# Queries and keys projected with the weights held, and rotated by crosswise products on VectorE

## The chip, the core and the metric

The kernel runs on one core of a Trainium2 chip. The metric is the time of one execution on the device in microseconds (us). The core has TensorE (PE, matrix products into PSUM), VectorE (DVE), ScalarE (ACT), GpSimd (POOL) and SyncE (SP, which here only issues transfers); each follows its own list of instructions, and they wait for each other by semaphores.

## The reference

An encoder layer for two requests of 512 tokens with 1024 features: a token mixer (retention and dilated attention side by side, gated, projected) and a mixture of 16 experts. What the change touches is the rotation of queries and keys in the mixer:

```python
def rotate(x, inv_freq):
    ang = pos[:, None] * inv_freq[None, :]
    x1, x2 = jnp.split(x, 2, axis=-1)
    return jnp.concatenate([x1 * cos(ang) - x2 * sin(ang), x2 * cos(ang) + x1 * sin(ang)], axis=-1)

proj = h @ w_in                                   # h: (512, 1024)
q = rotate(rq.reshape(B, T, 4, 128), ret_inv)     # retention: 4 heads of 128
qa = rotate(aq.reshape(B, T, 24, 64), att_inv)    # attention: 3 groups of 8 heads of 64
```

Keys are rotated in the same way. Attention runs in three groups with dilations 1, 4 and 16, and a softmax joins the groups; retention weighs the products of queries and keys with powers of a decay per head and direction.

## The kernel before

**Precision.** Products are made in three passes: each operand is split into a rounded part (hi, by ACT) and the rest (lo, by DVE or POOL), and hi x hi, hi x lo and lo x hi are summed in PSUM. So each unit of weights is loaded by SP into `w_raw` (two slots), rounded into `w_hi` and its rest written into `w_lo`, in three pieces (`W`, PIECES).

**Stages.** The two requests go through the mixer one after the other (`for b in range(NB)`). Each has an opening (an attention projection, woven into the normalisation of its tokens), then a loop of three turns, each a retention stage (`head_schedule`) and an attention stage (`attention_schedule`), then a fourth retention stage, the columns of the output projections and a closing. One attention stage projects two heads of 64 of each of the three groups; a retention stage one head. So the kernel has eight retention and eight attention projections, two of the latter in openings. The experts follow at the end.

**Words.** Every engine walks the same list of words and does its own part of each. `P u i` projects token tile i (128 tokens) with unit u; `R` turns a rotated tile; `S i` makes attention scores of a tile of queries; `I` joins the softmax statistics; `T`, `U` transpose the probabilities; `V` is their product with the values; `G` makes decays and the retention's gate; `K j` makes retention scores, `h`, `l`, `v`, `w` split them and the values, `O i` is their product and `A` transposes the result. The order of the words is each engine's order of instructions.

**Queries and keys before.** In a tile of the projection (L972 to L991) the hidden states are the held operand and the weights move: 24 matmuls, 384 columns wide in attention (128 columns each of queries, keys and values of one group), 256 in retention. Tokens come out on the partitions. DVE multiplies 256 columns by the cosine and, in two instructions, the halves by the sine with sign (`rotate`, L1946 to L1961), POOL adds the two (`add_rotation`, L789), PE turns the sum by two transposes (`R`, L1056 to L1073), and ACT, with DVE for operands that are split, copies it out of PSUM to `qk_t` or `rqk_hi` and `rqk_lo` (L1480 to L1502, L2004 to L2021). ACT copies the tile's values to `v_a` (L1467). `R` of a tile comes one tile later.

**Banks.** `ps_proj` has two banks, used in turn. PE waits for `s_proj_free` of the tile two before (L979). In attention ACT frees a bank with the values' copy, in retention DVE frees it after its rotation (L2213 to L2216).

**Loads.** SP's queue is in order: `load_retention` (L647) loads the retention's queries and keys, then moves the first group's values through memory so that they come shifted (`shift_values`, L632), then the values and gates in two halves; `load_attention` (L659) loads one unit for each group, with 12 KB in a row for each partition. A load waits until the rest of the unit that used the slot has been written.

Of the kernel before, what the change touches and what calls it, by code (L numbers as in the profile page):

```python
# [60 lines left out]
PER_HEAD = {"w": 6, "piece": 18, "proj": 20, "first": 1, "pair": 4, "turned": 4, "tr": 22, "sc": 12, "out": 6, "turn": 16, "rope": 16, "ret": 1,  # L61
            "score": 4, "step": 8, "link": 10, "cut": 1, "swap": 1}
PER_COL = {"w": 4, "piece": 5, "half": 1, "proj": 4 * COLS, "mix": COLS, "hi": COLS}
PER_BATCH = {"proj": 120, "mix": 8, "lo": 12}

HEAD_TILES = 80
# [60 lines left out]
def head_schedule():  # L127

    order = "P S0 P P S1 P S2 P P S3 P P I P P T0 U0 P T1 U1 P T2 U2"
    tiles = [(u, i) for u in range(3) for i in range(NT)]
    out, behind = [], [("R", NG - 1, NT - 1)]
    for word in order.split():
        if word != "P":
            out.append((word[0], *map(int, word[1:])))
            continue
        u, i = tiles.pop(0)
        out.append(("P", u, i))  # L140
        if i < len(PIECES):
            out.append(("W", i))
        if behind:
            out.append(behind.pop(0))
        if u == 0:
            behind.append(("R", None, i))
    assert not tiles and not behind
    return out


def attention_schedule(tail):

    extra = {0: (("T", 3),), 1: (("U", 3),), 2: (("V",), ("G",)), 3: (("K", 0), ("K", 1)),
             4: (("h", 0), ("K", 2), ("K", 3), ("l", 0)), 5: (("h", 1), ("v",), ("l", 1), ("w",)),
             7: (("O", 0), ("O", 1)), 8: (("O", 2), ("O", 3)),
             10: (("A", 0),), 11: (("A", 1),)} if tail else {}
    out, behind = [], []
    for n in range(NG * NT):  # L160
        g, i = divmod(n, NT)
        out.append(("P", g, i))
        if i < len(PIECES):
            out.append(("W", i))
        out.extend(extra.get(n, ()))
        if behind:
            out.append(behind.pop(0))
        behind.append(("R", g, i))
    return out


def opening_schedule(follows):

    words = attention_schedule(False)
    if not follows:
        first = [("Z", WARM_START), ("X", 0), ("F", 0), ("H", 0), ("Z", WARM_FIRST), ("F", 1), ("Q", 0, 0),  # L180
                 ("X", 1), ("F", 2), ("H", 1),
                 ("X", 2), ("X", 3), ("P", 0, 0), ("Q", 0, 1), ("H", 2), ("W", 0), ("P", 0, 1), ("R", 0, 0),
                 ("Q", 0, 2), ("H", 3), ("W", 1), ("P", 0, 2), ("R", 0, 1), ("W", 2), ("P", 0, 3), ("R", 0, 2)]
        return first + words[words.index(("P", 1, 0)):]
    first = [("H", 0), ("Y", 3), ("L", 1), ("Q", 0, 0), ("M", 3), ("H", 1), ("P", 0, 0), ("W", 0), ("N", 2),
             ("Q", 0, 1), ("L", 2), ("H", 2), ("P", 0, 1), ("N", 3), ("Q", 0, 2), ("R", 0, 0), ("W", 1),
             ("L", 3), ("H", 3), ("P", 0, 2), ("W", 2), ("R", 0, 1), ("E", 0), ("E", 1), ("P", 0, 3), ("R", 0, 2)]
    behind = {(1, 0): (("E", 2), ("E", 3)), (1, 1): (("B", 0),), (1, 2): (("B", 1),), (1, 3): (("B", 2),),
              (2, 0): (("B", 3),)}
    for word in words[words.index(("P", 1, 0)):]:  # L190
        first.append(word)
        if word[0] == "R":
            first.extend(behind.pop(word[1:], ()) if word[1] > 0 else ())
    return first
# [36 lines left out]
def hybrid_encoder(nc, x, w_a, w_b, w_c, w_ca, w_d, w_router, gain_c, gain_rows, decays, norm_final,  # L231
# [3 lines left out]
    with ctx:  # L235
# [15 lines left out]
        rope_r, _, _ = put("rope_r", [P, NT, 2, RDK // 2], F32)  # L251
        rope_a, _, _ = put("rope_a", [P, RES, 2, DH // 2], F32)
        mask0, _, _ = put("mask0", [P, 7 * P], BF16)
        mask12, _, _ = put("mask12", [P, 2 * P], BF16)
        dist, _, _ = put("dist", [P, 2, 7 * P], F16)
# [61 lines left out]
        v_a = [put(f"v_a{g}", [P, RES, P], F32)[0] for g in range(NG)]  # L317
        near, near_at, _ = put("near", [P, NT, 2, 2 * P], F32)
        prob_at = near_at + 6144
        far_at = near_at + 8192  # L320
        wide, _, _ = put("wide", [P, NT, 2, 2 * P], F32, at=far_at)
        v_shifted, _, _ = put("v_shifted", [P, SHIFTED, P], F32, at=prob_at + 19968)
        cursor[0] = prob_at + 24576
# [5 lines left out]
        rot1 = [put(f"rot1_{i}", [P, 256], F32)[0] for i in range(2)]  # L329
        rot2 = [put(f"rot2_{i}", [P, 256], F32)[0] for i in range(2)]  # L330
        cursor[0] += 256
# [13 lines left out]
        sd, _, sd_size = put("sd", [P, NT, T], F32, at=prob_at + 8192)  # L345
        decay, _, _ = put("decay", [P, 7 * P], F32, at=prob_at + 8192 + sd_size)

        sd_hi, _, _ = put("sd_hi", [P, NT, T], F32R, at=prob_at)
        sd_lo, _, _ = put("sd_lo", [P, NT, T], F32R, at=prob_at + 8192)
# [8 lines left out]
        assert cursor[0] == prob_at + 8192  # L358
# [16 lines left out]
        aff, _, _ = put("aff", [P, NT, NE], F32, at=prob_at + 8192 + 2 * 4 * KC * T)  # L375
# [192 lines left out]
        def natural(i):  # L568
            return slice(i * P, (i + 1) * P)
# [2042 lines left out]
```

## Time and profile before

| what | us |
|---|---|
| median of 3 runs (lowest to highest) | 2442.28 (2441.58 to 2443.16) |
| the profiled execution, its own time | 2441.73 |
| its span | 2439.9 |
| loop turn: retention stage, 180.20 to 222.64 | 42.44 |
| loop turn: attention stage, 113.56 to 180.20 | 66.64 |
| both openings, loops, columns and closings, up to about | 1340 |

The profile is of one execution. Each row of it gives a line of the code, an engine, an operation with its tiles, a count and a duration. Matmuls overlap each other, so their rows give more than the time from one start to the next; the chain of waits shows how much time a run of them takes. Granted clock of PE: 0.996 of full speed over the whole execution.

### The profile page before, as it was taken

Reading aid. Unit: us, or ns where it says so; the run is one execution under the profiler, and the core shown is the slowest. Engines: PE = TensorE matmul, PEld = TensorE weight load, DVE = VectorE, ACT = ScalarE, POOL = GpSimd, SP = SyncE. Lnnn points to the kernel's source line nnn. Section 1 sums busy time; section 2 is a strip of 40 time slices with the busy share of each in tenths; the row PEclk is TensorE's granted clock in tenths of the full one; section 3 lists DMA queues with packets and bytes.
Section 4 is the critical chain, followed back from the end, with each engine's and each line's share of the span. In section 5 each row is a group of like instructions: output and inputs, shape, how many; then the busy total and the mean of one; then the engine's idle time right before and its main releaser. Section 6 shows DMA issues by size and latency. Waiting matters only on the chain.

```text
span 2439.9 us, 36720 instructions
## 1 busy us (share of the span) xinstructions
PE 2412.3 (99%) x12864; PEld 2083.9 (85%) x12864; DVE 1623.7 (67%) x2119; ACT 1371.8 (56%) x1673; POOL 333.9 (14%) x287
## 2 busy tenths in 40 slices
PE   8999999999999999999998999999999999999998
PEld 7998989888898999988886888888888888888886
DVE  5455544544544554445345888888888888888897
ACT  4434444533434444345232777777777777777776
POOL 1313222100023223230002000000000000000000
PEclk9999999999999999999999999999999999999999
DMA  5212121224522212122236999999999999999998
GB/s 188 96 64 95 51 90 64 78 86 151 211 65 96 73 69 98 47 86 73 100 138 226 401 390 386 382 380 389 393 389 384 385 383 386 381 384 387 384 385 307
DMA packets 142321, 556.36 MB, mean 228 GB/s; under 512 B 10032, under 2 KB 17840, under 8 KB 134320
## 3 DMA queue, kind: packets, MB, share of 16 engines
q1 hardware_dynamic: 135200, 529.80, 57.2%
q0 software_dynamic: 7056, 25.69, 3.5%
q8 instruction: 40, 0.66, 0.1%
q14 instruction: 25, 0.20, 0.0%
HBM read 532.39 MB, written 23.07 MB: 228 GB/s over the span
## 4 chain that ended last, share of the span: by engine, by line
PE 96%; DVE 2%; ACT 1%; issue 1%; POOL 0%; DMA 0%; DVEq 0%; POOLq 0%; ACTq 0%; SPq 0%
PE bank L1327 43%; PE bank L987 20%; PE bank L1032 13%; PE bank L964 6%; PE bank L1007 4%; PE bank L1048 3%; PE bank L1160 2%; PE bank L1373 2%; PE bank L1141 1%; PE bank L1084 1%; PE bank L1121 1%; PE bank L1088 1%; PE bank L1127 1%; PE bank L1218 1%; POOL w_lo L803 0%
## 5 line engine op out<-in xcount | busy, mean ns | idle before, releaser
L2391 DVE TENSOR_TENSOR m_lo<-m_raw,m_hi 128x2048 fp32r<-128x2048 f32 x380 | 867.5, 2291 | 120.9 <-ACT m_hi L1787 117.5
L1787 ACT ACTIVATE m_hi<-m_raw 128x2048 fp32r<-128x2048 f32 x382 | 733.6, 1921 | 259.8 <-PE bank L1327 256.6
L987 PE MATMUL bank<-w_hi,h_hi 128*128 128x384 f32 (+1 forms) x1024 | 341.5, 333 | 1.7 <-DVE h_lo L2232 0.9
L987 PE MATMUL bank<-w_hi,h_lo 128*128 128x384 f32 (+1 forms) x1024 | 330.0, 322 | 0.0
L987 PE MATMUL bank<-w_lo,h_hi 128*128 128x384 f32 (+1 forms) x1024 | 329.4, 322 | 0.0
L1327 PE MATMUL bank<-m_hi,xs_hi 128*128 128x512 f32 x1032 | 321.0, 392 | 0.0
L1327 PE MATMUL bank<-m_hi,xs_lo 128*128 128x512 f32 x1032 | 317.9, 389 | 0.0
L1327 PE MATMUL bank<-m_lo,xs_hi 128*128 128x512 f32 x1032 | 317.8, 389 | 0.0
L1924 DVE TENSOR_TENSOR w_lo<-w_raw,w_hi 128x1152 fp32r<-128x1152 f32 (+4 forms) x110 | 140.9, 1282 | 212.3 <-ACT w_hi L1447 212.3
L1327 PEld LDWEIGHTS bank<-m_lo,xs_hi 128*128 128x128 f32 x1032 | 193.7, 188 | 40.5
L1327 PEld LDWEIGHTS bank<-m_hi,xs_lo 128*128 128x128 f32 x1032 | 193.7, 188 | 40.4
L1327 PEld LDWEIGHTS bank<-m_hi,xs_hi 128*128 128x128 f32 x1032 | 191.4, 188 | 38.2 <-DVE xs_lo L2413 0.2
L987 PEld LDWEIGHTS bank<-w_hi,h_hi 128*128 128x128 f32 x1024 | 193.1, 189 | 5.7 <-DVE h_lo L2232 1.7
L987 PEld LDWEIGHTS bank<-w_lo,h_hi 128*128 128x128 f32 x1024 | 193.5, 189 | 0.0
L987 PEld LDWEIGHTS bank<-w_hi,h_lo 128*128 128x128 f32 x1024 | 193.0, 189 | 0.0
L1447 ACT ACTIVATE w_hi<-w_raw 128x768 fp32r<-128x768 f32 (+4 forms) x182 | 180.2, 994 | 12.0 <-PE bank L1032 11.8
L1467 ACT ACTIVATE v_a<-bank 128x128 f32<-128x128 f32 x96 | 26.7, 278 | 277.6 <-DVE rot L1960 277.6
L792 POOL TENSOR_TENSOR rot<-rot,rot 128x256 f32<-128x256 f32 x128 | 94.4, 737 | 524.9 <-DVE rot L1960 524.9
L803 POOL TENSOR_TENSOR w_lo<-w_raw,w_hi 128x768 fp32r<-128x768 f32 (+2 forms) x72 | 142.8, 1996 | 106.1 <-ACT w_hi L1447 106.1
L1327 PE MATMUL bank<-m_hi,hid_hi 128*128 128x512 f32 x496 | 154.2, 392 | 0.0
L1327 PE MATMUL bank<-m_lo,hid_hi 128*128 128x512 f32 x496 | 152.7, 389 | 0.0
L1327 PE MATMUL bank<-m_hi,hid_lo 128*128 128x512 f32 x496 | 152.7, 389 | 0.0
(275 smaller groups left out, 3769.1 us busy)
## 6 DMA issues: line engine op xcount, KB each, us to landing
m_raw<-in_w_exp_gate SPq DMA_DIRECT2D x128, 1024.0 KB, 8.8
m_raw<-in_w_exp_up SPq DMA_DIRECT2D x128, 1024.0 KB, 7.6
m_raw<-in_w_exp_down SPq DMA_DIRECT2D x128, 1024.0 KB, 7.3
w_raw<-in_w_b SPq DMA_DIRECT2D x22, 1536.0 KB, 6.7
w_raw<-in_w_a SPq DMA_DIRECT2D x24, 1024.0 KB, 5.2
w_raw<-in_w_c SPq DMA_DIRECT2D x24, 1024.0 KB, 4.8
w_raw<-in_w_d SPq DMA_DIRECT2D x8, 1024.0 KB, 6.1
xt<-in_x SPq DMA_DIRECT2D x8, 512.0 KB, 8.3
```

What stands on the lines that cost most here:

```text
L792: pool.tensor_tensor(rot1[turn.slot][:, :], rot1[turn.slot][:, :], rot2[turn.slot][:, :], ALU.add).then_inc(s_rope, 1)
L803: ins = pool.tensor_tensor(w_lo[w.slot][:, cols], w_raw[w.slot][:, cols], w_hi[w.slot][:, cols].bitcast(F32), ALU.subtract)
L964: last = pe.matmul(sums, a[:, k, natural(i)], v[:, c, :, :], start=k == n == 0, stop=k == KC - 1 and n == 2)
L987: last = pe.matmul(ps_proj[:, proj.slot, 0:cols], a[:, c, tokens], v[:, c, :], start=c == n == 0, stop=c == chunks - 1 and n == 2)
L1007: last = pe.matmul(ps_proj[:, proj.slot, :], a[:, c, natural(i)], v, start=c == n == 0, stop=c == KC - 1 and n == 2)
L1032: last = pe.matmul(ps_proj[:, tile.slot, :], v[:, c, natural(cc)], a[:, c, :], start=c == n == 0, stop=c == chunks - 1 and n == 2)
L1048: last = pe.transpose(ps_tr[0:cols, tr.slot, rows * j:rows * (j + 1)], a, ident[0:rows, 0:rows])
L1327: mm = pe.matmul(ps[:, half, :], a[:, chunk + k, :], v[:, k, 512 * half:512 * (half + 1)], start=first and k == n == 0, stop=last and k == ...
L1447: act.activation(w_hi[w.slot][:, cols], w_raw[w.slot][:, cols], ACT.Copy)\
L1787: act.activation(m_hi[slot.slot][:, :, :], m_raw[raw.slot][:, :, :], ACT.Copy)\
L1924: ins = dve.tensor_tensor(w_lo[w.slot][:, cols], w_raw[w.slot][:, cols], w_hi[w.slot][:, cols].bitcast(F32), ALU.subtract)
L2391: dve.tensor_tensor(m_lo[slot.slot][:, :, :], m_raw[raw.slot][:, :, :], m_hi[slot.slot][:, :, :].bitcast(F32), ALU.subtract)\
```

## The change

Queries and keys are projected the other way round. A word `J u g` holds the weights of 128 columns (two heads of group g; u is 0 for queries, 1 for keys; in retention `J 0` is queries and `J 1` keys) and lets all 512 tokens move, so features come out on the partitions, turned already. DVE writes, for each block of 32 partitions (64 in retention), the product of the partner block with the signed sine to the block's own partitions of `crossed`, and then the product with the cosine to `rot`; with this it frees the bank. POOL adds the two, and for groups 1 and 2 writes the sum to `qk_t`, for the first group and retention back to `rot`, from where ACT and DVE take hi and lo (`R`). PE's transposes for `R` go. The third unit of attention is the values of all groups (`P 2 i`), which ACT copies 384 columns at a time to one tile `v_a`.

The tables of angles become [features, cosine or sine, 512 tokens]; that of retention shares its place with other tiles and is loaded once for each request. Units of attention now mix the three groups: each is loaded by three transfers (`load_pair`) in runs of 128 columns, 512 bytes. `shift_values` moves behind the load of the first half of values and gates and waits for all value tiles. One table of signed distances replaces the two for the decay.

The order of the words changes, and with it the place of everything between the projections. Retention: before `P S0 P P S1 P S2 P P S3 P P I P P T0 U0 P T1 U1 P T2 U2`, after `J S0 J S1 P S2 P S3 P P I P P T0 U0 P R0 T1 U1 P R1 T2 U2`. In attention the splits `W` of the next unit come at the start of a unit of J in one go (behind `u`) in place of one behind each tile.

```diff
+def turned_schedule(extra):
+    out, behind = [], []
+    for n in range(2 * NG):
+        u, g = divmod(n, NG)
+        if g == 0:
+            out += [("u",), ("W", 0), ("W", 1), ("W", 2)]
+        out.append(("J", u, g))
+        out.extend(extra.get(n, ()))
+        if behind:
+            out.append(behind.pop(0))
+        if g == 0:
+            behind.append(("R", u, 0))
+    return out
+def attention_schedule():
+    extra = {0: (("T", 3), ("U", 3)), 1: (("V",), ("G", 2)), 2: (("K", 0), ("K", 1)),
+             3: (("h", 0), ("K", 2), ("K", 3), ("l", 0)), 4: (("h", 1), ("v",), ("l", 1), ("w",)),
+             6: (("O", 0), ("O", 1)), 7: (("O", 2), ("O", 3)), 9: (("A", 0), ("A", 1))}
+    out = turned_schedule(extra)
+    for i in range(NT):
+        out.append(("P", 2, i))
...
+            def load_pair(h, u):
+                sp.wait_ge(s_wlo[w.slot], START + w.lap)
+                for g in range(NG):
+                    sp.dma_start(by_group(w_raw[w.slot][:, :])[:, g, :, :],
+                                 w_b[h, g].rearrange("p (c n) -> p c n", c=KC)[:, :, natural(u)])\
+                        .then_inc(s_wraw[w.slot], 16)
+                w.k += 1
...
+            def add_rotation(u, g, opening=0):
...
+                tile_read(pool, proj)
+                pool.tensor_tensor(rotated(u, g, turn), rot[turn.slot][:, :], crossed[turn.slot][:, :],
+                                   ALU.add).then_inc(s_rope, 1)
...
+            def project_pair(wh, wl):
+                pe.wait_ge(s_proj_free[proj.slot], START + proj.lap)
+                for c in range(KC):
+                    for n, (v, a) in enumerate(((wh, h_hi), (wl, h_hi), (wh, h_lo))):
+                        last = pe.matmul(ps_proj[:, proj.slot, :], v[:, c, :], a[:, c, :],
+                                         start=c == n == 0, stop=c == KC - 1 and n == 2)
+                last.then_inc(s_proj, 1)
...
-                        transposes([rot1[rope.slot][:, 0:P], rot1[rope.slot][:, P:2 * P]])
...
+            def rotate(u, i):
...
+                width = DH // 2 if u is not None else RDK // 2
+                for at in range(0, P, width):
+                    dst, src = slice(at, at + width), slice(at ^ width, (at ^ width) + width)
+                    dve.tensor_tensor(crossed[turn.slot][dst, :], ps_proj[src, proj.slot, :], table[src, 1, :], ALU.mult)
+                dve.tensor_tensor(rot[turn.slot][:, :], ps_proj[:, proj.slot, :], table[:, 0, :], ALU.mult)\
+                    .then_inc(s_proj_free[proj.slot], 1)
```

## Rows read from the trace of the kernel before

**Rows 1.** The page, part 1: busy time of engines, share of span, instructions.

```profile
PE 2412.3 (99%) x12864; PEld 2083.9 (85%) x12864; DVE 1623.7 (67%) x2119; ACT 1371.8 (56%) x1673; POOL 333.9 (14%) x287
```

**Rows 2.** The page, part 4: the chain that ended last, by line.

```profile
PE bank L1327 43%; PE bank L987 20%; PE bank L1032 13%; PE bank L964 6%; PE bank L1007 4%; PE bank L1048 3%; PE bank L1160 2%; PE bank L1373 2%; PE bank L1141 1%; PE bank L1084 1%; PE bank L1121 1%; PE bank L1088 1%; PE bank L1127 1%; PE bank L1218 1%; POOL w_lo L803 0%
```

**Rows 3.** Waits of PE: who waited for whom, total us, times, longest.

```profile
PE bank L964 <- POOL w_lo L803: 1.7, 8, 0.2
```

**Rows 4.** Busy time by stretch: length, engines' busy us (instructions), PEclk, DMA share, GB/s.

```profile
113.56:180.20 66.64, 66.64 (x453) 65.32 (x452) 34.98 (x78) 23.88 (x52) 8.12 (x11) 1.00 0.22 72
180.20:222.64 42.44, 42.22 (x285) 36.62 (x284) 20.23 (x83) 22.25 (x57) 21.88 (x14) 1.00 0.24 90
```

**Rows 5.** The chain in order of time, first turns of the loop: start, us, what.

```profile
129.15 1.75 PE bank L1127 x32
...
250.52 1.38 PE bank L1141 x6
...
256.52 4.20 PE bank L987 x24
...
260.93 4.17 PE bank L987 x24
...
289.52 2.88 PE bank L987 x24
292.40 0.22 PE bank L1048 x2
```

**Rows 6.** The chain in order of time, column stage of the second request.

```profile
1138.43 121.08 PE bank L1032 x534
```

**Rows 7.** Groups by line and shape on PE: count, busy us, mean ns, idle before.

```profile
L1048 PE MATMUL bank<-ident,rot 128*128 128x128 f32 x192 | 36.9, 274 | 0.6 <-DVE h_lo L2232 0.6
```

**Rows 8.** Groups by line and shape on POOL.

```profile
L803 POOL TENSOR_TENSOR w_lo<-w_raw,w_hi 128x512 fp32r<-128x512 f32 x18 | 23.2, 1290 | 24.6 <-ACT w_hi L1447 24.6
```

**Rows 9.** Groups by line and shape on DVE.

```profile
L1924 DVE TENSOR_TENSOR w_lo<-w_raw,w_hi 128x1152 fp32r<-128x1152 f32 x32 | 43.5, 1358 | 43.7 <-ACT w_hi L1447 43.7
...
L2052 DVE COPY wide<-bank 128x512 f32<-128x512 f32 x32 | 22.1, 691 | 52.4 <-PE bank L1048 52.4
...
L2111 DVE TENSOR_TENSOR sd_lo<-sd,sd_hi 128x1024 fp32r<-128x1024 f32 x12 | 14.6, 1217 | 0.0
...
L2059 DVE COPY att_t<-bank 64x512 f32 x12 | 8.3, 688 | 5.2 <-PE bank L1127 5.0
...
L2190 DVE COPY aff_pad<-bank 16x64 f32<-16x64 f32 x16 | 4.2, 261 | 0.7 <-PE bank L1048 0.5
```

**Rows 10.** DVE in order of time, attention stage: start, us, instruction, count, idle before.

```profile
131.04 1.41 DVE L2059 COPY att_t<-bank 64x512 f32 x2 [0.87 <-PE bank L1127]
...
139.42 1.28 DVE L2079 SCALAR_TENSOR_TENSOR sd<-bank,decay 128x512 f32<-128x512 f32 x2
140.61 0.28 DVE L2014 TENSOR_TENSOR q_lo<-bank,qk_t 128x128 fp32r<-128x128 f32 x1
```

**Rows 11.** ACT in order of time, the same stage.

```profile
136.86 1.06 ACT L1536 ACTIVATE v_g<-v_g 128x1024 f32<-128x1024 f32 x1
```

**Rows 12.** DMA issues by line: engine, count, KB each, median us until landing.

```profile
w_raw<-in_w_b SPq DMA_DIRECT2D x22, 1536.0 KB, 6.7
...
v_shifted<-v_kept SPq DMA_DIRECT2D x32, 112.0 KB, 2.7
```

**Rows 13.** DMA queue from 168.0 to 171.0: packets, MB, share of 16 engines.

```profile
q1 hardware_dynamic: 819, 0.39, 45.0%
```

**Rows 14.** POOL in order of time, end of a retention stage.

```profile
207.65 1.28 POOL L803 TENSOR_TENSOR w_lo<-w_raw,w_hi 128x512 fp32r<-128x512 f32 x1 [2.89 <-ACT w_hi L1447]
```

**Rows 15.** SP's issues in order of time, at the start.

```profile
2.14 0.90 SPq L673 DMA_DIRECT2D w_raw<-in_w_b  x2
```

**Rows 16.** POOL in order of time, 213 to 218: one split, then it with the next.

```profile
213.91 4.02 POOL L803 TENSOR_TENSOR w_lo<-w_raw,w_hi 128x1152 fp32r<-128x1152 f32 x1 [4.98 <-ACT w_hi L1447]
...
213.91 6.66 POOL L803 TENSOR_TENSOR w_lo<-w_raw,w_hi 128x1152 fp32r<-128x1152 f32 x2 [4.98 <-ACT w_hi L1447]
```

More of the change, by code:

```diff
@@ L60 @@
 HALVES = ((0, 4), (4, 8))
[L61 to L66, printed above, removed]
+PER_HEAD = {"w": 6, "piece": 18, "proj": 16, "first": 1, "pair": 2, "turned": 2, "tr": 10, "sc": 12, "out": 6, "turn": 8, "ret": 1,
+            "score": 4, "step": 8, "link": 10, "cut": 1, "swap": 1, "raw0": 2 * NG + 1, "raw1": NG + 2}
+PER_COL = {"w": 4, "raw0": 2, "raw1": 2, "piece": 5, "half": 1, "proj": 4 * COLS, "mix": COLS, "hi": COLS}
+PER_BATCH = {"proj": 104, "mix": 8, "lo": 12}
+PAIR_TILES = 2 * NG + NT
+HEAD_TILES = 64
 GATES_DONE = HEAD_TILES + (4 * (D // NC) - 2) * COLS
@@ L167, in attention_schedule @@
             out.append(behind.pop(0))
-        behind.append(("R", g, i))
+        if g == 0:
[8 more added lines that the diff above has]
+        out.append(("P", 2, i))
+        if i < len(PIECES):
+            out.append(("W", i))
+        out.extend(extra.get(2 * NG + i, ()))
@@ L672, in load_first_unit @@
                 last = part == len(OPENING) - 1
-                sp.dma_start(w_raw[w.slot][:, NBC * lo:NBC * hi], w_b[0, 0][:, NBC * lo:NBC * hi])\
-                    .then_inc(s_wraw[w.slot] if last else s_wpart[part], 16)
+                for g in range(NG):
+                    sp.dma_start(by_group(w_raw[w.slot][:, :])[:, g, lo:hi, :],
+                                 w_b[0, g].rearrange("p (c n) -> p c n", c=KC)[:, lo:hi, natural(2)])\
+                        .then_inc(s_wraw[w.slot] if last else s_wpart[part], 16)
                 if last:
@@ L945, in _ @@
         def _(pe):
-            t = some("w", "proj", "tr", "sc", "out", "rope", "ret", "step", "half", "turned", "cut", "swap")
+            t = some("w", "proj", "tr", "sc", "out", "turn", "ret", "step", "half", "turned", "pair", "cut", "swap")
             w, proj, tr, sc, outs = t["w"], t["proj"], t["tr"], t["sc"], t["out"]
@@ L985, in project @@
                             unit_ready()
-                    for n, (a, v) in enumerate(((hi, wh), (hi, wl), (lo, wh))):
-                        last = pe.matmul(ps_proj[:, proj.slot, 0:cols], a[:, c, tokens], v[:, c, :],
-                                         start=c == n == 0, stop=c == chunks - 1 and n == 2)
+                    for n, (a, v) in enumerate(((h_hi, wh), (h_hi, wl), (h_lo, wh))):
+                        last = pe.matmul(ps_proj[:, proj.slot, 0:NBC], a[:, c, tokens], v[:, :, c, :],
+                                         start=c == n == 0, stop=c == KC - 1 and n == 2)
                 if end is None:
@@ L1077, in attention_step @@
                     if i == 0:
[L1079 removed]
+                        pe.wait_ge(s_pair_lo, t["pair"].n())
+                        pe.wait_ge(s_rope, scored[0])
                     all_read(pe, s_sc_free, sc)
@@ L1435, in _, with loaded @@
         def _(act):
-            t = some("w", "proj", "tr", "sc", "out", "turn", "ret", "score", "mix", "hi", "first", "turned", "swap")
+            t = some("w", "proj", "tr", "sc", "out", "turn", "ret", "score", "mix", "hi", "first", "turned", "swap",
+                     "raw0", "raw1")
             w, proj, tr, sc, outs = t["w"], t["proj"], t["tr"], t["sc"], t["out"]
-            began = [0]
+            began, spun = [0], {}
+            def loaded(transfers):
+                raw = t[("raw0", "raw1")[w.slot]]
+                raw.k += transfers
+                act.wait_ge(s_wraw[w.slot], 16 * raw.n())
             def split_unit(size, part=None):
@@ L1640, in run @@
                             sizes.pop(0)
+                    elif what == "u":
+                        began[0] = proj.n()
+                    elif what == "J":
+                        turn = t["turn"]
+                        spun[None if kind == "head" else arg[0], arg[1]] = (turn.slot, turn.n(1))
+                        turn.k += 1
+                        proj.k += 1
                     elif what == "P":
```

417 lines of the change are left out of this document (194 added, 223 removed).

## The prediction

> **What bounds the kernel now.** I read the page first, from its top: TensorE (PE) is busy for 99% of the span [rows 1], and the chain that ended last lies on PE nearly from end to end; among its lines L987, where queries, keys and values are projected, has 20%, and L1048, where most transposes are issued, 3% [rows 2]. Then the waits of PE: the only one that recurs in the mixer is that of L964 for GpSimd's split of the weights, 0.2 us in each of the eight heads [rows 3]. Last the table by stage: one turn of the loop over heads is a retention stage of 42.4 us and an attention stage of 66.6 us, PE is busy in all but 0.2 us of it, at the full clock (PEclk 1.00, that is 2.4 GHz), while VectorE (DVE) is busy for about half [rows 4]. So in the mixer the sum of PE's instructions sets the time. Whoever takes instructions from PE gains their issue time, until another engine's chain gets longer than PE's. The expert stage, from 1340 us on, isn't touched, so all that follows is about the first 1300 us.
>
> **What PE loses and gains.** A pair of turning transposes stands behind every projected tile and takes 0.22 us in the chain; tile and pair repeat every 4.41 us (256.52 to 260.93), and 24 matmuls of 384 columns alone are 4.17 us [rows 5]. The new J items are 24 matmuls with the weights held and 512 tokens moving. That form is there already: the column stage issues 534 such matmuls in 121.08 us, 0.2267 us each, so a J is 5.44 us [rows 6]. Attention: before 12 x 4.41 = 52.9 us; after 6 x 5.44 + 4 x 4.17 = 49.3 us, a gain of 3.6 us. Retention: before 4 x (2.88 + 0.22) = 12.4 us [rows 5]; after 2 x 5.44 = 10.9 us, a gain of 1.5 us. The columns are the same before and after; what goes is the transposes and the fixed part of fewer matmuls. The groups by line count 192 transposes of rotated tiles in attention [rows 7], two for each of 12 tiles in eight stages; retention has two for each of 4 tiles in eight stages. Eight times 3.6 + 1.5 is 41 us.
>
> **What the other engines get.** ACT loses the evacuations of the transposed tiles and copies values in 4 wide pieces instead of 12; it is no bound before and gets lighter. GpSimd adds 8 tiles of 512 columns a turn in place of 16 of 256; its split of 512 columns, the same kind of instruction, takes 1.29 us [rows 8], so this is some 10 us of a turn, about as much as before. DVE gets heavier. Three products for 128 tokens go, one of 256 columns and two of 128; a J has four crosswise products of 32 partitions x 512 and one of 128 x 512. No row has 32 partitions x 512. A copy of 64 partitions x 512 takes 688 ns and one of 128 x 512 takes 691 ns [rows 9], so I take 0.69 us for any of them: columns count, not partitions. Below that a price can't lie, as the columns pass one behind the other in both rows; above it may be double (a rival, below).
>
> How closely do they follow each other? Two products that start at the same partition take 1.19 us until the third instruction starts (139.42 to 140.61), 0.60 us each. The two copies that start at partition 0 and at 64 take 1.41 us together, so the second starts 0.72 us after the first: nothing overlaps [rows 10]. Crosswise products change their starting partition each time, so they are nearest to the second row, and I take 0.72 us for them and 0.60 us behind the last: 4 x 0.72 + 0.6 = 3.5 us for a J of attention, 2.0 us for one of retention. If they overlapped after all it would be 3.0 us.
>
> The Trainium skill, "VectorE: DVE Perf Modes", section "Two Vector instructions with no wait between them", says that a Vector instruction that starts in another quadrant of 32 partitions than the last one is held until all before it have finished. The pair at 0 and 64 agrees; by the rule the sum is the one above, without it each rotation would be 0.5 us shorter.
>
> **Where DVE gets onto the path.** The slack must be looked for in the attention stage of the loop, as the two banks for projections couple the engines: the n-th tile needs the bank of the tile two before it, which DVE frees at the end of its rotation. Start the count where the products with the values end on PE (129.15 + 1.75 = 130.90 [rows 5]). After that DVE computes the decay exponents and ACT the exponentials and the gate, which ends at 137.92 (136.86 + 1.06), 7.0 us later [rows 11]. In the new order the rounding of the first queries, R(0,0), stands on ACT behind this gate and on DVE ahead of the rotation of J(0,2). So DVE's chain runs: 7.0; R(0,0) on ACT and DVE 0.6 + 0.7; rotation of J(0,2) 3.5; two score tiles 1.2 [rows 10]; three splits of the next weights 3.4 (two of 1152 columns at 1.28, one of 768 at 0.88, by the 1358 ns of the first and the 80 ns by which such instructions overlap [rows 9]); rotation of J(1,0) 3.5; two more score tiles 1.2; the rest of one half of the decayed scores 1.2 [rows 9]; rotation of J(1,1) 3.5: 25.8 us, and with 0.4 us of handovers 26.2 us until the bank for the first value tile is free. PE needs for the same stretch four J, 21.8 us, and four score tiles at 1.38 us for two, 2.8 us [rows 5]: 24.6 us. So PE waits about 1.6 us in a turn, in two or three places: ahead of J(1,2) and of the first value tile, perhaps a little ahead of the third score tile. There are six such turns: 10 us. What stands on DVE behind the waiting R(0,0) is the rotation of J(0,2), and for that PE waits two tiles later. In the two openings there is neither gate nor decay between, and DVE's chain fits.
>
> In the retention stage nothing new ends last. The second half of the values waits for GpSimd's last split, which waits for the exponentials of S3. In the new order S3, two half tiles and I stand ahead of it as before, so the whole group moves up, and the 0.2 us stays [rows 3].
>
> **Loads.** The weights come in runs of 512 bytes (128 columns of one group), 3072 runs for a unit. Nearest rows: the shifted values, also runs of 512 bytes, land 2.7 us after their issue, against 6.7 us for a unit now [rows 12]; in the 3 us of their transfer 819 packets take 45% of 16 engines [rows 13], 26 ns each, so a unit is 5 us of all engines. If the queue's own pace in that window (3 us for 819) were the limit, it would be 11 us. The tightest unit, the keys, is issued when GpSimd has finished its last split of the stage (207.65 + 1.28 = 208.93 [rows 14]), and ACT asks for it at the start of attention, 222.64 [rows 4]: 13.7 us. Both ends plus some 2 us of latency fit, so I cost it at nothing; what lies over 14 us would delay ACT's splits, the copies behind them, and from about 3 us more PE. The values' shift moves behind the load of the first half of values and gates and delays only the second half, which is needed some 16 us into the stage. At the start the first unit has nine transfers in place of three, and an issue costs SP 0.45 us [rows 15]: tokens come up to 2.8 us later on the queue. ACT takes them one by one and the rotations of the first tiles have gone from DVE, so I take 1 us of loss (bounds: 0.7 us gained to 2.8 us lost).
>
> **The sum.** The profiled execution took 2441.73 us, 1.8 us more than its span and 0.5 us below the median of the runs. 2441.7 - 41 + 10 + 1 = 2411.7; I forecast 2412 us. From no wait (3.0 us a rotation) to 1 us more in every turn and loss at the start it is 2401 to 2420.
>
> **Rivals.** (1) The rotations overlap, or handovers are shorter, and DVE keeps up: 2400 to 2403 us. For it: the margin is 1.6 us in 26. (2) GpSimd and DVE hold each other up. A GpSimd split of 1152 columns took 4.02 us, the next of the same size 6.66 - 4.02 = 2.64 us [rows 16]; the first ran while DVE scaled the probabilities. Longer additions now lie beside DVE's subtractions of two SBUF tiles; three lie in the chain above, and at up to 1.3 us for each of two of them a turn loses up to 2.6 us more: 6 x 2.6 = 16 us, 2428 us. Against it: before, an addition seldom meets such a subtraction, so no row shows DVE held. The Trainium skill, "SBUF — State Buffer", section "SBUF: two separate sides", says that a Vector instruction with two SBUF inputs and a GpSimd instruction that reads SBUF exclude each other; by that this rival would come in full. (3) Slower: a crosswise product of 32 partitions out of PSUM to other partitions runs at half rate, 1.4 us. Twelve of them lie in the chain of a turn: 12 x 0.7 = 8.4 us on top of 1.6 us, six times 10 us = 60 us, 2461 us, with some more in the openings. The gain is gone from a price of about 1.15 us ((41 / 6 - 1.6) / 12 = 0.44 us more). Against it: the 64-row copy costs what the 128-row one does; the one copy to other partitions among the rows, 16 x 64 in 0.26 us, is too short to tell [rows 9]. (4) The loads of short runs land 5 us too late in each turn: 30 us back, about 2440 us, no change.
>
> **How the numbers follow.** Forecast with its own bounds (2404 to 2420) 0.55; DVE keeps up 0.15; GpSimd against DVE (2420 to 2432) 0.17; slower 0.07; late loads 0.06, of which most is no change. A measurement of this kernel can tell some 0.2% (5 us) from no change. Faster 0.88, same 0.05, slower 0.07. The range that leaves out no more than 2 in 10 is 2399 to 2430.
>
> **What would show it.** In the profile after: no transposes of rotated tiles; J items at 0.227 us a matmul; a turn of about 105.8 us in place of 109.3; PE waiting in total 8 to 12 us for DVE's rotation, all of it in the attention stage; crosswise products of 0.69 us whose starts stand 0.72 us apart; units landing in under 12 us. PE without such waits would say (1), DVE's subtractions longer than their 1358 ns rival (2), crosswise products of over 1.1 us rival (3), ACT waiting for w_raw rival (4).

## The result and the profile after

The changed kernel takes 2428.97 us (2428.32 to 2429.49), the kernel before 2441.58 us beside it: a ratio of 0.9947, 95% interval 0.9932 to 0.9962. That is 12.6 us less, where the forecast was 29.6 us less. The profiled execution took 2428.97 us, span 2427.1 us, so the steps of the sum can be held against it directly: 30.0 us were forecast between the two profiled executions, 12.8 us came.

The page of the changed kernel, first line of part 1 and the chain by engine. Before, PE was busy for 99% of the span [rows 1] and the chain lay on it nearly throughout [rows 2].

```profile
PE 2382.1 (98%) x11840; PEld 1981.7 (82%) x11840; DVE 1739.6 (72%) x1961; ACT 1341.7 (55%) x1481; POOL 329.0 (14%) x223
...
PE 86%; DVE 7%; issue 4%; ACT 2%; POOL 0%; DMA 0%; DVEq 0%; ACTq 0%; POOLq 0%; SPq 0%
```

PE has lost 30.2 us of busy time, but 14% of the chain now lies elsewhere. PE's waits in the mixer (waiter, releaser: us in all, times, longest) say where; before there was only the first, with 1.7 us [rows 3]:

```profile
PE bank L985 <- POOL w_lo L828: 8.5, 8, 1.1
...
PE bank L1078 <- DVE wide L2086: 3.8, 6, 0.6
...
PE bank L1006 <- DVE rot L1987: 3.6, 12, 0.4
PE bank L1017 <- DVE rot L1987: 3.3, 6, 0.6
...
PE bank L1157 <- DVE sd L2113: 1.0, 6, 0.2
```

One turn of the loop by stage, retention and then attention (length, busy us of PE, PEld, DVE, ACT, POOL with instructions, PEclk, DMA share, GB/s). It answers to [rows 4]:

```profile
174.60:217.31 42.71, 40.99 (x229) 32.92 (x228) 22.86 (x74) 21.39 (x52) 20.28 (x11) 1.00 0.42 115
217.31:283.22 65.91, 64.58 (x383) 56.53 (x382) 46.44 (x67) 21.22 (x34) 9.28 (x6) 1.00 0.19 56
```

A turn is 108.62 us, where it was 109.33 from score tile to score tile. The two windows of [rows 4] add up to less, as that of the retention stage begins 0.24 us behind its first matmul (179.96). Begun there, it is:

```profile
179.95:222.64 42.69, 42.47 (x287) 36.87 (x286) 20.48 (x84) 22.25 (x57) 21.88 (x14) 1.00 0.25 92
```

So the attention stage is 0.7 us shorter, and the retention stage is not shorter at all: PE is busy in it for 1.5 us less and idle for 1.5 us more.

The groups of VectorE (count, busy us, mean ns, idle before). The crosswise products cost what was forecast; the three groups under them take longer than their size asks for (before, `stats` had 245 ns and `v_lo` 1218 ns; a subtraction of 128 x 512 takes 690 ns where nothing holds it). Two of the means mix cases: `rqk_lo` takes 2.02 us at each R0 of the six turns, 1.47 us at R0 of the fourth heads and 0.69 us at every R1, and `stats` takes 1.1 us once in each of the eight heads:

```profile
L1986 DVE TENSOR_TENSOR crossed<-bank,rope_a 32x512 f32<-32x512 f32 x192 | 131.9, 687 | 31.4 <-PE bank L1017 22.5 <-issue 3.8 <-DVE k_lo L2052 1.4
L1986 DVE TENSOR_TENSOR crossed<-bank,rope_r 64x512 f32<-64x512 f32 x32 | 22.0, 688 | 52.3 <-PE bank L1017 52.0
L2038 DVE TENSOR_TENSOR rqk_lo<-rot,rqk_hi 128x512 fp32r<-128x512 f32 x16 | 20.6, 1289 | 34.6 <-ACT rqk_hi L1522 34.6
L2149 DVE TENSOR_TENSOR v_lo<-v_g,v_hi 128x1024 fp32r<-128x1024 f32 x6 | 13.9, 2319 | 0.0
L2076 DVE TENSOR_SCALAR stats<-top 128x4 f32<-128x4 f32 x32 | 13.9, 434 | 3.6
```

The smallest of them sits on the path. In order of time, all engines, around the last score tile S3 of a retention stage (start us, us, instruction, idle before):

```profile
196.88 1.85 POOL L828 TENSOR_TENSOR w_lo<-w_raw,w_hi 128x768 fp32r<-128x768 f32 x1 [1.20 <-ACT w_hi L1482]
...
197.65 1.10 DVE L2076 TENSOR_SCALAR stats<-top 128x4 f32<-128x4 f32 x1
198.79 0.51 ACT L1537 ACTIVATE near<-near,stats 128x256 f32<-128x256 f32 x1 [2.08 <-DVE stats L2076]
...
200.78 0.62 ACT L1482 ACTIVATE w_hi<-w_raw 128x512 fp32r<-128x512 f32 x1
...
201.57 1.26 POOL L828 TENSOR_TENSOR w_lo<-w_raw,w_hi 128x512 fp32r<-128x512 f32 x1 [2.84 <-ACT w_hi L1482]
...
202.89 0.50 PE L985 MATMUL bank<-w_hi,h_hi 128*128 128x512 f32 x1 [1.08 <-POOL w_lo L828]
```

Four numbers per partition are scaled in 1.10 us instead of 0.17: the instruction starts while GpSimd splits W1 (196.88 to 198.73) and ends when that ends. The row itself doesn't name GpSimd; only the two ends that meet do. Behind it hang the exponentials of S3, the rounding of W2 on ScalarE, its split on GpSimd, and the value tile P(2,0) on PE, all late by 0.9 us.

The second new wait, at U2, 212 to 217 us:

```profile
214.16 2.02 DVE L2038 TENSOR_TENSOR rqk_lo<-rot,rqk_hi 128x512 fp32r<-128x512 f32 x1 [3.93 <-ACT rqk_hi L1522]
...
216.10 0.68 DVE L2086 COPY wide<-bank 128x512 f32<-128x512 f32 x1
...
216.93 0.63 PE L1078 MATMUL bank<-ident,wide 128*128 128x128 f32 x4 [0.64 <-DVE wide L2086]
```

R0's remainder, too, lies beside a split of GpSimd (213.78 to 215.63) and takes 2.02 us, and the copy that frees U2's bank stands behind it.

The third, in the attention stage: ScalarE (two lines) is at the gate, then at R(0,0), whose input GpSimd had finished at 228.04; VectorE stands still for 3.9 us and the rotation of J(0,2), whose bank is full at 238.6, begins at 241.53:

```profile
239.01 1.06 ACT L1564 ACTIVATE v_g<-v_g 128x1024 f32<-128x1024 f32 x1
239.98 0.61 ACT L1526 ACTIVATE qk_t<-rot 128x512 fp32r<-128x512 f32 x1
...
240.62 0.69 DVE L2049 TENSOR_TENSOR q_lo<-rot,qk_t 128x512 fp32r<-128x512 f32 x1 [3.91 <-ACT qk_t L1526]
241.53 2.79 DVE L1986 TENSOR_TENSOR crossed<-bank,rope_a 32x512 f32<-32x512 f32 x4 [0.21 <-DVE q_lo L2049]
```

### The profile page after: what moved, and what is told of

It reads as the page before. It is cut to its first block, busy times and chain, and to the rows that moved or that the text cites. A ratio compares the mean times of both kernels' runs of the same rounds, so it can differ in the third digit from the quotient of the medians.

```text
span 2427.1 us, 33606 instructions
## 1 busy us (share of the span) xinstructions
PE 2382.1 (98%) x11840; PEld 1981.7 (82%) x11840; DVE 1739.6 (72%) x1961; ACT 1341.7 (55%) x1481; POOL 329.0 (14%) x223
## 4 chain that ended last, share of the span: by engine, by line
PE 86%; DVE 7%; issue 4%; ACT 2%; POOL 0%; DMA 0%; DVEq 0%; ACTq 0%; POOLq 0%; SPq 0%
PE bank L1354 43%; PE bank L1062 13%; PE bank L1017 9%; PE bank L985 5%; PE bank L1006 4%; PE bank L1037 4%; PE bank L1400 2%; PE bank L1078 2%; PE bank L1176 1%; DVE crossed L1986 1%; DVE w_lo L1954 1%; PE bank L1100 1%; PE bank L1137 1%; PE bank L1104 1%; DVE sd_lo L2145 1%
## 5 line engine op out<-in xcount | busy, mean ns | idle before, releaser
L1017 PE MATMUL bank<-h_hi,w_hi 128*128 128x512 f32 x512 | 203.6, 398 | 3.3 <-DVE rot L1987 3.3
L1017 PE MATMUL bank<-h_lo,w_hi 128*128 128x512 f32 x512 | 199.5, 390 | 0.0
L1017 PE MATMUL bank<-h_hi,w_lo 128*128 128x512 f32 x512 | 199.5, 390 | 0.0
L1482 ACT ACTIVATE w_hi<-w_raw 128x768 fp32r<-128x768 f32 (+4 forms) x182 | 175.2, 994 | 29.1 <-PE bank L1017 17.1
L828 POOL TENSOR_TENSOR w_lo<-w_raw,w_hi 128x768 fp32r<-128x768 f32 (+2 forms) x72 | 137.5, 1924 | 194.7 <-ACT w_hi L1482 194.6
L1986 DVE TENSOR_TENSOR crossed<-bank,rope_a 32x512 f32<-32x512 f32 x192 | 131.9, 687 | 31.4 <-PE bank L1017 22.5
L1017 PEld LDWEIGHTS bank<-h_hi,w_hi 128*128 128x128 f32 x512 | 96.1, 188 | 27.0 <-DVE rot L1987 5.8
L920 POOL DMA_INDIRECT y<-scaled,index_add x15 | 26.1, 1743 | 673.1 <-ACT scaled L1863 673.1
L985 PE MATMUL bank<-w_hi,h_hi 128*128 128x512 f32 x256 | 104.9, 410 | 8.5 <-POOL w_lo L828 8.5
L1017 PEld LDWEIGHTS bank<-h_lo,w_hi 128*128 128x128 f32 x512 | 96.1, 188 | 20.5
```

Source lines behind the costliest of these rows:

```text
L828: ins = pool.tensor_tensor(w_lo[w.slot][:, cols], w_raw[w.slot][:, cols], w_hi[w.slot][:, cols].bitcast(F32), ALU.subtract)
L985: last = pe.matmul(sums, a[:, k, natural(i)], v[:, c, :, :], start=k == n == 0, stop=k == KC - 1 and n == 2)
L1017: last = pe.matmul(ps_proj[:, proj.slot, :], v[:, c, :], a[:, c, :], start=c == n == 0, stop=c == KC - 1 and n == 2)
L1482: act.activation(w_hi[w.slot][:, cols], w_raw[w.slot][:, cols], ACT.Copy)\
L1986: dve.tensor_tensor(crossed[turn.slot][dst, :], ps_proj[src, proj.slot, :], table[src, 1, :], ALU.mult)
```

## Experiments

The starting theory has three places: the held scaling of S3 (all eight heads), R0 in front of U1's copy (the six turns), and R(0,0) behind the gate (the six turns). For each there is one edit that takes away what is late, and a rival by which the edit does nothing. The time of a kernel is known to about 0.15%, some 4 us, by the intervals below; the length of a turn repeats within 0.1 us in each trace and so tells smaller differences. It is given as the mean of the three turns of the first request, from score tile to score tile; in the changed kernel it is 108.61 us.

### The scaling of the maxima on ScalarE

```diff
-                    dve.tensor_scalar(stats[:, 0, 0, :, i, :], top[:, i, :, :], -DH ** -0.5, None, ALU.mult)\
-                        .then_inc(s_sm, 1)
...
+                    act.activation(stats[:, 0, 0, :, i, :], top[:, i, :, :], ACT.Copy, scale=-DH ** -0.5).then_inc(s_sm, 1)
```

> Only the scaling of a score tile's maxima (128 x 4 elements) moves from VectorE to ScalarE, just ahead of the exponentials that use it; all orders stay. Theory 'held': in the changed kernel VectorE's scaling for S3 takes 1.10 us (from 197.65) because it is held until GpSimd's split W1 is over; the exponentials of S3, ScalarE's rounding W2, GpSimd's split W2 and the tile P(2,0) are late by that. Then PE's wait L985 <- POOL w_lo falls from 1.08 us a time, 8.5 us in all, to 0.3 us or less, 2 us in all, and the time is 2421 to 2424 us. Rival 'spacing': S2 and S3 now stand one half tile apart, and ScalarE reaches W2 late whoever scales; then the wait stays at 0.8 us or more and the time is 2428 to 2431 us.

Measured: 2418.73 us, ratio to the kernel before 0.9906 (0.9891 to 0.9921). ScalarE does the step in 0.21 us. The wait is back at its value of [rows 3]:

```profile
PE bank L985 <- POOL w_lo L828: 1.8, 8, 0.2
```

The theory 'held' stands, 'spacing' falls: nothing in the order was touched. The gain, 10.2 us, is larger than expected, because the wait for U1's copy fell as well, below what the trace lists: with P(2,0) earlier, R0's remainder starts shortly before GpSimd's second split ends and so gets in ahead of the third, instead of starting 0.4 us behind the third's start:

```profile
211.82 0.83 DVE L2040 TENSOR_TENSOR rqk_lo<-rot,rqk_hi 128x512 fp32r<-128x512 f32 x1 [3.93 <-ACT rqk_hi L1522]
212.07 2.28 POOL L828 TENSOR_TENSOR w_lo<-w_raw,w_hi 128x768 fp32r<-128x768 f32 x1
```

The remainder takes 0.83 us, and now the split is longer, 2.28 us where it was 1.85. T2 and U2 together take PE 1.12 us, where the changed kernel had 1.62 (215.69 to 217.31). A turn is 107.22 us.

### R0 and R1 behind U2

```diff
-    order = "... P T0 U0 P R0 T1 U1 P R1 T2 U2"
+    order = "... P T0 U0 P T1 U1 P T2 U2 R0 R1"
```

> Only R0 and R1 of the retention stage (rounding of the rotated retention queries and keys, ScalarE, and their remainder, VectorE) move from in front of T1 and T2 to behind U2. Theory: the copy of U1 stands on VectorE behind R0's remainder, which ends 2.0 us after its start because GpSimd's splits hold it, and U2 on PE waits for U1's bank. Then PE's wait L1078 <- DVE wide (3.8 us in 6 places that the trace shows, 0.6 us each) is gone and the time is 2424 to 2426 us. Rival: the copies are late for another reason (the scaling of the probabilities ahead of them), or the 1.2 us that ScalarE now spends ahead of the next splits come back as waits in the attention stage; then 2428 us or more.

Measured: 2424.44 us, ratio 0.9924 (0.9910 to 0.9937), 4.5 us less, as expected. By the times alone that is at the edge of the noise, but a turn is 107.75 us, 0.86 us less, the wait for `wide` is gone and T2 and U2 take 0.79 us. R0's remainder, with no split beside it, takes 0.69 us instead of 2.02, as R1's did before. The later splits on ScalarE brought no new wait.

### R(0,0) ahead of the gate

```diff
-        if g == 0:
+        if g == 0 and ("R", u, 0) not in extra.get(n, ()):
...
-    extra = {0: (("T", 3), ("U", 3)), 1: (("V",), ("G", 2)), 2: (("K", 0), ("K", 1)),
+    extra = {0: (("T", 3), ("U", 3), ("R", 0, 0)), 1: (("V",), ("G", 2)), 2: (("K", 0), ("K", 1)),
```

> Only R(0,0) of the loop's attention stage (rounding of the rotated first queries and its remainder) moves ahead of J(0,1), so that it stands ahead of the decay and the gate on ScalarE and VectorE. Theory 'order': VectorE stands still from 236.7 to 240.6 waiting for ScalarE, which is at the decay and the gate, and the rotation of J(0,2) starts 2.8 us after its bank is full; every later rotation carries that. Then PE's waits for rot and sd (7.9 us in all) fall to under 2 us and the time is 2418 to 2421 us. Rival 'load': VectorE simply has too much to do between the first score tile and the value tiles, in whatever order; then the waits stay at 5 us or more and the time is 2425 us or more.

Measured: 2414.98 us, ratio 0.9888 (0.9873 to 0.9903), 14 us less and so more than expected. The rotation of J(0,2) now begins as soon as its bank is full, no wait for `rot` or `sd` is left, and a turn is 106.17 us. VectorE of that kernel (the bank of J(0,2) is full at 235.8):

```profile
225.96 0.69 DVE L2049 TENSOR_TENSOR q_lo<-rot,qk_t 128x512 fp32r<-128x512 f32 x1 [1.47 <-ACT qk_t L1526]
...
236.07 2.79 DVE L1986 TENSOR_TENSOR crossed<-bank,rope_a 32x512 f32<-32x512 f32 x4 [2.13 <-PE bank L1017]
```

Its attention stage (214.54 to 278.02) is 63.48 us, 2.4 us less than in the changed kernel, with as much work on VectorE (46.43 against 46.44 us). So the same amount of work fits once one step stands in another place: 'order' stands, 'load in whatever order' falls. (The last experiment shows that less work in the old order would have done it, too.)

### The three together

> The three edits together. If the three waits are independent, the gains add: 2428.97 - 6.5 - 3.7 - 9.5 = 2409 us (2406 to 2413), PE waiting in the mixer for under 4 us in all. Rival: once one wait is gone the next engine is late by nearly as much (each gain hides another); then 2416 us or more. In both cases a J stays at 5.6 us and a turn of the loop cannot get under 108.63 - 2.8 = 105.8 us.

Measured: 2402.19 us (2400.11 to 2403.02), ratio 0.9834 (0.9820 to 0.9847). This beats both kernels, and it is below the 2406 to 2413 us expected. The gains add nearly in full, 10.2 + 4.5 + 14.0 = 28.7 us against 26.8 us measured. The turns say it more exactly: 1.39 + 0.86 + 2.44 = 4.69 us against 4.21 us, and the 0.5 us between them is the part of U2's wait that the first edit removes as well as the second. One turn by stage:

```profile
170.84:211.82 40.98, 40.75 (x230) 33.03 (x228) 18.85 (x68) 20.84 (x54) 20.89 (x11) 1.00 0.45 120
211.82:275.24 63.42, 63.42 (x383) 56.77 (x382) 47.31 (x68) 22.68 (x37) 9.30 (x6) 1.00 0.19 58
```

PE is idle for 0.23 us in a turn, as before the change [rows 4]. The floor that I had named, 105.8 us, was wrong: the turn is 104.40 us. I had taken 5.6 us for every J; with the banks free in time, three of the eight J of a turn take 5.44 us from start to start and the others 5.54 to 5.64.

### Is it the time, or the kind of instruction, that is held?

```diff
-                    dve.tensor_scalar(stats[:, 0, 0, :, i, :], top[:, i, :, :], -DH ** -0.5, None, ALU.mult)
+                    for side in range(2):
+                        for a in range(2):
+                            last = dve.tensor_scalar(stats[:, 0, 0, side, i, a:a + 1], top[:, i, side, a:a + 1],
...
```

> The scaling of a score tile's maxima stays on VectorE, at its place; it is only issued as four instructions of one element per partition (128 x 1) instead of one of four (128 x 4). Theory 'held by what the instruction is': one element per partition leaves nothing to read two at a time, so VectorE doesn't need what GpSimd's split occupies. Then the four for S3 start 0.06 to 0.17 us apart and end within 0.7 us, although W1 is running on GpSimd; PE's wait L985 <- POOL w_lo falls from 8.5 us to under 4 us and the time is 2420 to 2426 us. Rival 'held by time': any VectorE instruction between SBUF tiles waits for GpSimd's split; then the first of the four takes about 0.9 us, the wait stays at 8 us or more (a little longer than before by the three extra instructions), and the time is 2429 to 2432 us.

Measured: 2418.16 us, ratio 0.9903 (0.9887 to 0.9920), a little below the range expected; PE's wait for `w_lo` is 3.0 us. GpSimd's split and the four instructions lie beside each other, and nothing is held, in any of the eight heads:

```profile
195.89 1.84 POOL L828 TENSOR_TENSOR w_lo<-w_raw,w_hi 128x768 fp32r<-128x768 f32 x1 [1.20 <-ACT w_hi L1482]
196.49 0.34 DVE L2078 TENSOR_SCALAR stats<-top 128x1 f32<-128x1 f32 x4
...
200.98 0.50 PE L985 MATMUL bank<-w_hi,h_hi 128*128 128x512 f32 x1 [0.38 <-POOL w_lo L828]
```

So the same scaling, on the same engine, at the same place beside the same split, takes 0.34 us in four pieces and 1.10 us in one. 'Held by time' falls. Put together with the two other edits:

> The four one-element instructions on VectorE together with R0 and R1 behind U2 and R(0,0) ahead of J(0,1). By theory 'held by what the instruction is' this stands beside the version with the scaling on ScalarE: 2401 to 2406 us, PE waiting for w_lo under 4 us in all. By 'held by time' the wait of 8.5 us is still there: 2410 to 2414 us.

Measured: 2403.72 us, ratio 0.9842 (0.9825 to 0.9858), beside the 2402.19 us with the scaling on ScalarE. PE waits 3.0 us in all for `w_lo`.

### What the crosswise products cost

The four (two) products across partitions are replaced by one of 128 x 512 that stays in its partitions. The features of the partner block are thus left out of the rotation: the run is a price and no alternative.

```diff
-                for at in range(0, P, width):
-                    dst, src = slice(at, at + width), slice(at ^ width, (at ^ width) + width)
-                    dve.tensor_tensor(crossed[turn.slot][dst, :], ps_proj[src, proj.slot, :], table[src, 1, :], ALU.mult)
+                dve.tensor_tensor(crossed[turn.slot][:, :], ps_proj[:, proj.slot, :], table[:, 1, :], ALU.mult)
```

> The version with all three edits (2402.2 us), with the four crosswise products of a rotation (two for retention) replaced by one product of 128 x 512 that keeps its partitions: the partner's partitions are left out of the computation, so this is only a price. VectorE is 2.1 us shorter in each attention J and 0.7 us in each retention J, over 80 us in all. Theory: with R(0,0) moved, the rotations lie wholly beside PE's work; the time stays within 0.15% of 2402 us (2399 to 2406). Rival: the crosswise products still cost PE time, by banks that come free a little late; then 2396 us or less.

Measured: 2402.76 us, against 2402.19 us with them, and a turn is 104.40 us in both: with the three edits the length of the crosswise products costs nothing that the runs can tell. The same replacement alone in the changed kernel:

> The changed kernel with nothing else but that replacement (the partner's partitions left out; only a price). Theory: in the loop's attention stage VectorE's chain from the values' end to the first value tile is 26.2 us against PE's 24.6 us; three rotations stand in it, so 3 x 2.1 us less makes it 19.9 us and PE's waits for rot and sd (7.9 us) go, as with R(0,0) moved: 2414 to 2419 us. The waits of the retention stage (w_lo 8.5 us, wide 3.8 us) stay, as no rotation stands in them. Rival: the rotations' length isn't what is late in the attention stage; then the waits for rot stay at 4 us or more and the time is 2423 us or more.

Measured: 2403.33 us, ratio 0.9841 (0.9825 to 0.9857), well below the 2414 us expected at least. The attention stage came out as expected (63.45 us, no wait for `rot` or `sd`), but the expectation that the retention stage would keep its waits was wrong. The wait for `wide` is gone from the list (R0's remainder takes 0.83 us, T2 and U2 1.12 us), and PE's wait for `w_lo` is down to 1.7 us, though the scaling is still one instruction on VectorE. Its trace at S2 and S3:

```profile
188.75 1.84 POOL L828 TENSOR_TENSOR w_lo<-w_raw,w_hi 128x768 fp32r<-128x768 f32 x1 [3.30 <-ACT w_hi L1482]
189.39 1.22 DVE L2074 TENSOR_SCALAR stats<-top 128x4 f32<-128x4 f32 x1
...
193.36 0.17 DVE L2074 TENSOR_SCALAR stats<-top 128x4 f32<-128x4 f32 x1
193.64 1.85 POOL L828 TENSOR_TENSOR w_lo<-w_raw,w_hi 128x768 fp32r<-128x768 f32 x1 [3.05 <-ACT w_hi L1482]
```

Now W0 holds the scaling of S2 for 1.2 us. ScalarE rounds W1 behind S2's exponentials, so that the split of W1 comes later too: it starts 0.28 us after S3's scaling instead of 0.77 us before it, and misses it. A rotation of J1 that is 0.7 us shorter, ahead of S1's maxima on VectorE, is thus enough to decide which of the two score tiles is hit, and only the second has PE right behind it. That the shift comes from J1's rotation is read from the rows, not tried by itself. So the three waits have two remedies: the three edits with the rotations as long as they are, or rotations that are shorter with everything in its old place. Neither the length nor the places alone make them.

## Why the prediction was right or wrong

**The step that failed** is "In the retention stage nothing new ends last [...] the whole group moves up, and the 0.2 us stays". I counted what stands between S3 and P(2,0), and that is indeed the same. But S2 now stands one half tile ahead of S3, so ScalarE reaches W1 later, seen from S3. In the changed kernel the split of W1 runs from 2.07 to 3.92 us after the start of S3 on PE (194.81), and VectorE comes to the scaling at 2.84 us. Before, the same split (the second of the two in the row) had ended at 204.76, 2.94 us after S3's start (201.82), as the scaling began there at 204.66 and took 0.17 us:

```profile
201.14 3.62 POOL L803 TENSOR_TENSOR w_lo<-w_raw,w_hi 128x768 fp32r<-128x768 f32 x2 [4.73 <-ACT w_hi L1447]
...
201.82 0.39 PE L1084 MATMUL bank<-qk_t 64*128 64x256 f32 x2
...
204.66 0.17 DVE L2042 TENSOR_SCALAR stats<-top 128x4 f32<-128x4 f32 x1
```

It was a margin of next to nothing, and it could be read. What a hit costs could be read, too, from the trace of before, at the first score tile of the same stage:

```profile
184.70 1.84 POOL L803 TENSOR_TENSOR w_lo<-w_raw,w_hi 128x768 fp32r<-128x768 f32 x1
...
186.09 0.47 DVE L2042 TENSOR_SCALAR stats<-top 128x4 f32<-128x4 f32 x1
```

My sentence "no row shows DVE held" overlooked this one: 0.47 us, ending with GpSimd's split. Price of the step: P(2,0) starts 1.51 us after I instead of 0.60, in eight heads 7.3 us. The order is not all of it: with shorter rotations the same order lets the scaling of S3 go free by 0.28 us, as the last experiment showed.

**R0 and R1** have no term in my sum. In the new order they stand ahead of U1's copy and in the stretch of GpSimd's three splits; 1.62 instead of 0.79 us for T2 and U2, in six turns 5.0 us. A step that is put ahead of another on the same engine delays it by its length, here also by what holds it; this should have been a term.

**PE's own gain** was sized well: 5.1 us forecast for a turn, 4.9 us in the kernel without the waits (109.33 to 104.40). In the six turns this is some 1 us short: a J is 5.44 us, as forecast, between matmuls of 384 or 512 columns, but 5.54 to 5.64 us next to score tiles, transposes and the products with the values; the long uniform stretch of [rows 6] doesn't hold that handover.

**The wait in the attention stage** was forecast at its place, with its cause and very nearly its size. From the end of the values (232.98) to the first value tile (259.29) it took 26.3 us where I had 26.2 for VectorE's chain; and without the wait, in the kernel with the three edits, 24.6 us (227.43 to 252.03), as forecast for PE. First PE lines of that stretch's ends, the changed kernel and then the one with the three edits:

```profile
232.98 0.50 PE L1017 MATMUL bank<-h_hi,w_hi 128*128 128x512 f32 x1
...
259.29 0.44 PE L1006 MATMUL bank<-w_hi,h_hi 128*128 128x384 f32 x1 [0.24 <-DVE rot L1987]
```

```profile
227.43 0.50 PE L1017 MATMUL bank<-h_hi,w_hi 128*128 128x512 f32 x1
...
252.03 0.33 PE L1006 MATMUL bank<-w_hi,h_hi 128*128 128x384 f32 x1
```

But I stopped the count at the first value tile. One more rotation follows, and ahead of it rival (2) shows itself:

```profile
259.31 2.20 POOL L816 TENSOR_TENSOR qk_t<-rot,crossed 128x512 f32<-128x512 f32 x1 [4.69 <-DVE rot L1987]
...
260.28 2.32 DVE L2149 TENSOR_TENSOR v_lo<-v_g,v_hi 128x1024 fp32r<-128x1024 f32 x1
...
266.97 0.44 PE L1006 MATMUL bank<-w_hi,h_hi 128*128 128x384 f32 x1 [0.38 <-DVE rot L1987]
```

GpSimd's addition and VectorE's remainders hold each other up, 0.9 us on one side and 1.1 us on the other, and PE waits for the rotation of J(1,2) ahead of P(2,1). The stage is 2.5 us longer than without waits (65.91 against 63.42), not 1.6: in six turns 14.9 us, where I had 10. That v_lo is the cause of this last part is argued from the rows, not tried by itself; R(0,0) moved ahead gives enough slack to cover it, as the remainder still takes 2316 ns in the kernel with the three edits.

**The start** lost nothing. From the first matmul of the projections to the first score tile it is 59.24 us (12.36 to 71.60), where it was 61.27 us (12.64 to 73.91), so 2.0 us less. Of this, 1.3 us is the 3.6 us gained in the opening less one J (5.53) in place of one tile and pair (3.26) ahead of the score tile. So 0.7 us is gained where I had a loss of 1.0, at the edge of my bounds. The first matmul itself stands anywhere from 11.90 to 13.58 us in the traces of the changed kernel and its variants; what moves it is not known.

```profile
71.60 0.39 PE L1100 MATMUL bank<-qk_t 64*128 64x256 f32 x2
```

**The sum** is best taken at the first matmul of the experts, which the change doesn't touch. It stands at 1339.21 us before and at 1324.91 us after: 14.3 us of the 30.0 came. In the kernel with the three edits it stands at 1298.31 us, 40.9 us earlier than before, so PE's gain, 41 in my sum, is there when nothing waits. The waits are 7.3 + 5.0 us in the retention stage and 14.9 us in the attention stage, 27.2 us where I had 10. Of the 15.7 us missing, 12.3 us are thus the retention stage's and 4.9 us the attention stage's; the loss of 1.0 us at the start didn't come, and the first score tile stands 0.5 us earlier than with the three edits (71.60 and 72.07): 12.3 + 4.9 - 1.0 - 0.5 = 15.7. The other 1.5 us of the 17.2 between 30.0 and 12.8 lie in the expert stage, which takes 1102.23 us from there to the end, where it took 1100.67. Both lengths occur among the eight variants, 1100.7 us in four and 1102.2 us in four, with nothing changed there; so this part can't be put down to the change, and its cause is open.

**The rivals.** (1) VectorE keeps up: no. (3) Crosswise products at half rate: no, 687 ns for 32 partitions and 688 ns for 64, four in 2.79 us, 0.70 us from start to start; both estimates held. (4) Late loads: no; 512 KB in runs of 512 bytes land 6.3 us after their issue, and ScalarE waits for them 1.1 us in the whole execution, where it was 0.4. (2) GpSimd and VectorE hold each other up: this is the cause of most that was missing. That the time is so near the price I gave it (2428 us) is luck, as more than two thirds of it lie not where I had put it. I looked for it in the remainders of the attention stage; it sat in the retention stage, for 7.3 us on an instruction of four elements and for 5.0 us on R0's remainder, a subtraction as I had named it but in a stage where I had booked nothing. The Trainium skill, "SBUF — State Buffer", section "SBUF: two separate sides", names both kinds: a Vector instruction with two SBUF inputs, and one in a mode that uses two ports; whichever starts first blocks the other for its whole length. The trace agrees with both (2.02 us for `rqk_lo` of R0, 1.10 us for `stats`). I had drawn on the first half of the rule only.

## What to carry to other kernels

- When the order of steps changes, compare for each helper on the path not only what stands ahead of it, but what other engines do at that moment, before and after: a margin of 0.1 us between two engines is a term of the sum, with both its ends.
- Beside GpSimd's work between SBUF tiles, look among VectorE's shortest instructions for the costly victims; issue tiny scalings with one element per partition, or give them to ScalarE.
- Work that is ready early (here R(0,0), ready 12 us before its turn) belongs ahead of a step that waits for another engine, not behind it; moving that one line took 14.0 us off. The length of the crosswise products has no price of its own: it cost 25.6 us in the changed kernel (2403.33 us without it), and nothing that the runs can tell once the three steps were moved.

## What the runs showed of the hardware

- A `tensor_scalar` of 128 x 4 between SBUF tiles was held until GpSimd's subtraction ended, 1.10 and 1.22 us instead of 0.17; four of 128 x 1 (145 ns each, 0.34 us together) were not held beside the same subtraction. The Trainium skill, "VectorE: DVE Perf Modes", section "Mode 2×_2P — use both read ports for one tensor", says that the mode that takes both ports cuts the outermost dimension longer than one into two halves. One element per partition has no such dimension, and the runs agree.
- The masks and maxima that VectorE computes out of PSUM ran at their usual 0.42 us beside the same split of GpSimd.
- A product of 512 columns that reads PSUM in some partitions and writes SBUF in others took as long for 32 and 64 partitions (687 and 688 ns) as one of 128 that stays in its own (692 ns). Successive ones in other partitions don't overlap: 0.70 us from start to start, against 0.61 us from the start of the product with the cosine to the start of the instruction behind it.
- In the kernel with the three edits, twenty-four matmuls of 512 columns took 5.44 us between matmuls of 384 or 512 columns that use all 128 rows, and 5.63 to 5.64 us where score tiles of 64 rows follow.
